# Wide key products, key sums one step behind them, value tiles spread over six chunks, and an output begun ahead of its normed rows

## The diff under test

The two key products of a query become one operation over 1024 columns, and its sum by head, one operation too, moves to the next step ahead of that step's product. The one-hot masks are made four at a time. GpSimd issues its key gathers after every second mask. Chunk 1 of the scan's rows gets a buffer of its own and is loaded at query 24. The value tiles 8 to 31 of the first half are gathered and multiplied in chunks 1 to 6 instead of 1 to 5. The scaled triangle that is the right-hand side of the decay sums (`segR`) is made by ScalarE in eight operations per chunk instead of by VectorE in one. The norm of the first six row tiles moves behind the results of chunk 7, and the attention half of the first output tile is multiplied ahead of the sample's scan and the normed rows. The state sums and two waits move accordingly.

```diff
-        prod = [XB[:, 8192 + 512 * n:8704 + 512 * n] for n in range(2)]
+        prod2 = XB[:, 8192:9216].rearrange("p (a n) -> p a n", a=2)
+        OH4 = QITf[:, 1024:1536].bitcast(BF16).rearrange("p (j s) -> p j s", j=4)
...
-        cvc = [XB[:, 8192:9216].rearrange("p (c r) -> p c r", c=8)] + [cv[:, :, n * P:(n + 1) * P] for n in range(1, NT)]
+        cvc = [a.rearrange("p (c r) -> p c r", c=8) for a in (XB[:, 8192:9216], QITf[:, 3072:4096])]
+        cvc += [cv[:, :, n * P:(n + 1) * P] for n in range(2, NT)]
...
+        VALUES_A = {2: 1, 3: 2, 5: 5, 6: 7}
+        VALUES_B = {1: 0, 3: 3, 4: 4, 5: 6}
+        GATHERED = {2: (2, 3), 3: (4,), 4: (5,), 5: (6, 7)}
...
+                    if q == 24:
+                        sp.dma_start(cvc[1], cv_rows[:, :, P:2 * P]).then_inc(s_conv_in[1], 16)
                 sp.wait_ge(s_key_sums, 2 * NS)
-                sp.dma_start(cvc[0], xbcs.rearrange("(c p) r -> p c r", p=P)[:, :, 0:P]).then_inc(s_conv_in[0], 16)
+                sp.dma_start(cvc[0], cv_rows[:, :, 0:P]).then_inc(s_conv_in[0], 16)
                 for n in range(done, NT):
                     block_io(n)
 
-                cv_rows = xbcs.rearrange("(c p) r -> p c r", p=P)
-                sp.dma_start(cv[:, :, P:3 * P], cv_rows[:, :, P:3 * P]).then_inc(s_conv_in[1], 16)
+                sp.dma_start(cvc[2], cv_rows[:, :, 2 * P:3 * P]).then_inc(s_conv_in[4], 16)
...
-                    for tile in (2 * u, 2 * u + 1) if u < 4 else (NG + u - 4,):
-                        gather(tile)
+                    for v in (u,) if u < 2 else (u - 1, u) if par else ():
+                        for tile in (2 * v, 2 * v + 1) if v < 4 else (NG + v - 4,):
+                            gather(tile)
...
-                    if 2 <= n < 2 + (LATE - 2 * NS - NG) // NG:
-                        for tile in range(2 * NS + NG * (n - 1), 2 * NS + NG * n):
+                    for u in GATHERED.get(n, ()):
+                        for tile in range(2 * NS + 4 * u, 2 * NS + 4 * u + 4):
                             gather(tile)
...
-                    if 2 <= n <= 5:
-                        values(2 * n - 3)
-                    if n == 6:
+                    if n in VALUES_A:
+                        values(VALUES_A[n])
+                    if n == NT - 1:
                         new_values(1)
                     chunk_b(n)
                     if n == 0:
                         probs_back()
                     for b in CARRIED.get(n, ())[0:1]:
                         carried_state(b, n)
-                    if 1 <= n <= 4:
-                        values(2 * n - 2)
+                    if n in VALUES_B:
+                        values(VALUES_B[n])
                     for b in CARRIED.get(n, ())[1:2]:
                         carried_state(b, n)
...
-                ssm_transposes(0)
-                ssm_transposes(1)
-                sample_b()
+                def behind_attention_part():
+
+                    ssm_transposes(0)
+                    sample_b()
+                    ssm_transposes(1)
+                    for j in range(4):
+                        ins = pe.transpose(ps[:, 2, j * P:(j + 1) * P], ST[:, j * P:(j + 1) * P], ident[:, :])
+                    ins.then_inc(s_final_T, 1)
+                    pe.wait_ge(s_w_out[1], 16)
+
+                pe.wait_ge(s_y_read, 2 * NT)
                 pe.wait_ge(s_state, 2 * NT - 1)
-                for j in range(4):
-                    ins = pe.transpose(ps[:, 2, j * P:(j + 1) * P], ST[:, j * P:(j + 1) * P], ident[:, :])
-                ins.then_inc(s_final_T, 1)
-                pe.wait_ge(s_w_out, 32)
+                pe.wait_ge(s_w_out[0], 16)
 
...
                     for k in range(KT):
+                        if k == 4 and p == 0:
+                            behind_attention_part()
                         if k == 4 and t < NT:
                             pe.wait_ge(s_ssm_T_out, p + 1)
                         if k == 4:
-                            if p < 4:
-                                new_states(2 * p)
+                            if 1 <= p <= 4:
+                                new_states(2 * p - 1)
                             if 1 <= p <= 4:
...
+                def seg_rhs(n):
+
+                    if n:
+                        act.wait_ge(s_seg, n)
+                    for h in range(H):
+                        nc.scalar.mul(segR[:, h, :], upto[:, :], Adt[:, n, h:h + 1]).then_inc(s_seg_in, 1)
+
                 act.wait_ge(s_norm_init, 1)
+                seg_rhs(0)
...
+                    if n + 1 < NT:
+                        seg_rhs(n + 1)
...
-                    for j, q in enumerate(quad(k)):
-                        V.tensor_scalar(OHn[j], iotab, slot31[:, q:q + 1], None, ALU.is_equal).then_inc(s_last_hot, 1)
-
-                def key_logits(q):
+                    at = NS // 2 * (k // 4)
+                    mine = slot31[:, at:at + 16].rearrange("p (j r) -> p j r", r=4)[:, :, k % 4:k % 4 + 1]
+                    V.tensor_tensor(OH4, iotab[:, None, :].to_broadcast([P, 4, 256]), mine.to_broadcast([P, 4, 256]),
+                                    ALU.is_equal).then_inc(s_last_hot, 4)
+
+                def key_product(q):
 
                     if q >= 2:
                         dve.wait_ge(s_q_row[q % 2], 16 * (q // 2))
                     if q:
                         dve.wait_ge(s_key_sums, 2 * q)
-                    for half in range(2):
-                        n = 2 * q + half
+                    for n in (2 * q, 2 * q + 1):
                         dve.wait_ge(s_G[n % NG], 16 * (n // NG + 1))
-                        V.tensor_tensor(prod[half], G[n % NG], qbc[q % 2], ALU.mult).then_inc(s_G_used, 1)
-                    for half in range(2):
-                        dve.wait_ge(s_G_used, 2 * q + half + 1)
-                        col = (half * NS + q) * H
-                        V.tensor_reduce(Lsb[:, col:col + H], prod[half].rearrange("p (h d) -> p h d", h=H), X_AXIS, ALU.add).then_inc(s_key_sums, 1)
+                    at = 512 * (2 * q % NG)
+                    V.tensor_tensor(prod2, hTf[:, at:at + 1024].rearrange("p (a n) -> p a n", a=2),
+                                    qbc[q % 2][:, None, :].to_broadcast([P, 2, AW]), ALU.mult).then_inc(s_G_used, 2)
+
+                def key_sum(q):
+
+                    dve.wait_ge(s_G_used, 2 * q + 2)
+                    V.tensor_reduce(Lsb.rearrange("p (a c) -> p a c", a=2)[:, :, q * H:q * H + H],
+                                    prod2.rearrange("p a (h d) -> p a h d", h=H), X_AXIS, ALU.add).then_inc(s_key_sums, 2)
...
+                    if 1 <= p <= NS:
+                        key_sum(p - 1)
                     if p + 1 in BIAS_STEPS:
                         last_hot(BIAS_STEPS.index(p + 1))
                     if p < NS:
-                        key_logits(p)
+                        key_product(p)
...
-                def seg_rhs(n):
-                    if n:
-                        dve.wait_ge(s_seg, n)
-                    V.tensor_tensor(segR, bc(Adt[:, n, :], P, P), upto[:, None, :].to_broadcast([P, H, P]), ALU.mult).then_inc(s_seg_in, 1)
-
-                seg_rhs(0)
...
-                seg_rhs(1)
                 chunk_operands(0)
                 for n in range(NT):
-                    if n + 2 < NT:
-                        seg_rhs(n + 2)
                     if n == 0:
                         sample_normalise()
                     if n + 1 < NT:
                         chunk_operands(n + 1)
                     if n == NT - 2:
+                        own_columns(0)
                         sample_rhs()
-                    if n == 5:
-                        own_columns(0)
                     if n == NT - 1:
                         sample_operands()
-                        ssm_norm(0)
                     chunk_results(n)
+                ssm_norm(0)
                 dve.wait_ge(s_state, 2 * NT - 1)
                 dve.wait_ge(s_y_gated, NT)
+                dve.wait_ge(s_new_values, 2)
...
-                ssm_norm(1)
...
+                ssm_norm(1)
...
```

More of the change, by code:

```diff
@@ L277, in build @@
         pstrip = KIT[:, 768:960].bitcast(BF16).rearrange("p (a c) -> p a c", a=3)
-        strip = [[QITf[:, 1024:1536], QITf[:, 2880:3392]], [QITf[:, 0:512], QITf[:, 512:1024]]]
+        strip = [[QITf[:, 1024:1536], WA[:, 0:512]], [QITf[:, 0:512], QITf[:, 512:1024]]]
         own = [KIT[:, 0:512], R2[:, 2560:3072]]
@@ L285, in build @@
         SMx = QITf[:, 2304:2880].rearrange("p (g s) -> p g s", g=2)
-        Pnew = QITf[0:NS, 3392:3648]
-        fmask = QITf[:, 3648:3904]
+        Pnew = WK[0:NS, 2048:2304]
+        fmask = KIT[:, 0:256]
         gateT = KIT[:, 256:768]
@@ L1664, in build @@
         s_g_ssm = sem("s_g_ssm")
-        s_w_out = sem("s_w_out")
+        s_w_out = [sem(f"s_w_out{n}") for n in range(2)]
         s_ssm_T = sem("s_ssm_T")
@@ L1678, in build @@
         s_q_row = [sem(f"s_q_row{n}") for n in range(2)]
```

(34 more changed lines are left out.)

## The computation

```python
# sample attention: 256 selected keys and values per query, from a paged cache
phys = page_table[bi, pidx // PAGE_SIZE]
ksel = jnp.where(in_past, cache_k[layer, phys, off], k_new[bi, nidx])
vsel = jnp.where(in_past, cache_v[layer, phys, off], v_new[bi, nidx])
logits = jnp.einsum('bthd,btkhd->bthk', q, ksel) * (HEAD_DIM ** -0.5) + bias
probs = jax.nn.softmax(logits, axis=-1)
out = jnp.einsum('bthk,btkhd->bthd', probs, vsel)
# scan, for each chunk of 128 rows
Lm = jnp.exp(segsum(Adt))
y_diag = jnp.einsum('bclhn,bcshn->bhcls', C, B) * Lm  @ X
states = decayed sum over chunks of B^T X
y = y_diag + C @ states * jnp.exp(A_cs)
# joined
ssm = rmsnorm((y + d_skip * xs) * silu(z), g_ssm)
out = jnp.concatenate([att, ssm], axis=-1) @ w_out
y_out = x + rmsnorm(out, g_post)
```

## Baseline

| | us |
| - | - |
| median of three runs | 1076.81 |
| profiled execution, its own time | 1074.81 |
| its span | 1073.0 |
| TensorE busy in the span | 972.9 |
| VectorE busy | 764.1 |
| ScalarE busy | 496.3 |
| GpSimd busy | 266.6 |

### Its profile

How to read it: one execution, slowest core, us unless ns; L and a number is a source line. 1 busy time by engine, 2 the same in 40 slices (tenths; PEclk the granted TensorE clock), 3 DMA queues, 4 the chain that set the end, 5 groups by cost and what they waited for, 6 DMA issues and landing times. The chain is left out here.

```text
span 1073.0 us, 13526 instructions
## 1 busy us (share of the span) xinstructions
PE 972.9 (91%) x4671; PEld 517.3 (48%) x4671; DVE 764.1 (71%) x1555; ACT 496.3 (46%) x876; POOL 266.6 (25%) x272
## 2 busy tenths in 40 slices
PE   5999988999999998998999986787898978899996
PEld 4775324444444444444444553355566645543443
DVE  3512677579988998999998448998898866833233
ACT  5322563448787887125454535654666222210102
POOL 0000000000000000005424238885664381224200
PEclk9999999999999998999999985888999998899999
DMA  9203102403131311124101358755445885437411
GB/s 307 86 4 110 69 11 93 157 20 121 40 111 40 103 58 52 59 92 176 41 21 50 98 145 265 237 164 145 128 129 172 272 294 180 153 105 231 147 59 44
DMA packets 66216, 128.46 MB, mean 120 GB/s; under 512 B 9348, under 2 KB 27196, under 8 KB 65636
## 3 DMA queue, kind: packets, MB, share of 16 engines
q1 hardware_dynamic: 54596, 85.28, 23.3%
q0 software_dynamic: 11552, 42.32, 13.0%
HBM read 103.23 MB, written 24.35 MB: 119 GB/s over the span
## 5 line engine op out<-in xcount | busy, mean ns | idle before, releaser
L896 PE MATMUL ps<-WA,hT 128*128 128x512 f32 x448 | 193.3, 593 | 0.3 <-ACTq L1155 0.3
L1430 DVE TENSOR_SCALAR_CACHE_REDUCE R<-scores,bracket 128x512 f16<-128x512 f32 (+4 forms) x160 | 151.9, 1009 | 1.1
L896 PEld LDWEIGHTS ps<-WA,hT 128*128 128x128 f32 x448 | 84.8, 190 | 106.2 <-issue 106.2
L680 POOL TENSOR_TENSOR WK<-WK,pt 128x512 f16<-128x512 f16 x32 | 48.2, 1517 | 352.5 <-DVE WK L1474 352.5
L1170 ACT ACTIVATE XB<-XB,bracket 32x4100 f16<-32x4100 f32 x32 | 118.7, 3709 | 13.9 <-DVE bracket L1425 13.9
L947 PE MATMUL ps<-hT,WA 128*128 128x512 f32 x256 | 114.8, 604 | 0.2 <-ACT XB L1186 0.2
L947 PEld LDWEIGHTS ps<-hT,WA 128*128 128x128 f32 x256 | 48.4, 194 | 58.8 <-issue 58.7
L1793 POOL DMA_INDIRECT hT<-in_cache_k,row_index x64 | 69.3, 1083 | 10.6 <-issue 8.7
L746 PE MATMUL ps<-WA,hT 128*128 128x296 f32 x256 | 66.1, 417 | 0.3 <-DMA WA<-in_w_in 0.3
L1857 PE MATMUL ps<-WA 64*128 64x512 f32 (+3 forms) x192 | 48.5, 618 | 16.0 <-DVE nmx L2408 15.2
L2331 DVE TENSOR_TENSOR XB<-hT,QIT 128x512 f32<-128x512 f32 x64 | 56.7, 923 | 8.2 <-DMA hT<-in_cache_k,row_index 4.5
(11 more groups left out here) (397 smaller groups left out, 1745.5 us busy)
## 6 DMA issues: line engine op xcount, KB each, us to landing
WA<-in_w_in SPq DMA_DIRECT2D x7, 2048.0 KB, 8.3
XB<-in_x_prompt SPq DMA_DIRECT2D x16, 512.0 KB, 6.1
QIT<-out_proj SPq DMA_DIRECT2D x32, 256.0 KB, 4.0
out_proj<-QIT SPq DMA_DIRECT2D x28, 256.0 KB, 2.0
XB<-out_proj SPq DMA_DIRECT2D x6, 1024.0 KB, 9.8
xbc_t<-R SPq DMA_DIRECT2D x8, 528.0 KB, 2.9
out_y_prompt<-R SPq DMA_DIRECT2D x8, 512.0 KB, 2.9
XB<-xbc_t SPq DMA_DIRECT2D x1, 2560.0 KB, 12.0
```

Source lines behind the costliest of these rows:

```text
L680: nc.gpsimd.tensor_tensor(OBV[par][:, 1, :, :].rearrange("p c (b t) -> p c b t", t=TD), OB[par].rearrange("p c (b t) -> p c b t", t=TD), p ...
L896: ins = pe.matmul(ps[0:m, n % 3, :], hT[:, k, t * P:t * P + m], W[:, buf, k, :], start=(k == 0), stop=(k == KT - 1))
L1430: V.tensor_scalar(junk[:, offs[n]:offs[n] + L], SC[:, offs[n]:offs[n] + L], mid[:, k:k + 1], None, ALU.is_ge, ALU.add, accum_out=cnt[:, k: ...
```

## On the chip

Run time went down by 1.6%.

The changed kernel takes 1059.2 us as the median of four runs (1057.6 to 1061.18), the kernel before 1076.09 us beside it: a ratio of 0.9844, with a 95% interval from 0.9807 to 0.9881. It is faster by 17 us. Its profiled execution spans 1055.8 us, against 1073.0 us before.

What follows compares the result with a forecast made beforehand. VectorE has the most work in attention and value gathers pace the middle chunks. The gains sum to 24 to 25 us; less overlaps, 19 us come off 1076.8, giving 1058 us (1046 to 1069 us).

Steps and rivals of the forecast that it cites:

- attention: Sample attention, 645 to 826 us: fewer, wider VectorE operations and masks save 11 us, of which some 8 reach the end.
- the decay operand: Scan chunks: the 1.22 us right-hand side leaves VectorE, which sets the pace in about four chunks; 4 us.
- chunk 1: Scan start: chunk 1 comes from memory before attention ends, so most of a 5.81 us transfer leaves the chain; 3 to 4 us.
- the hand-over: Scan to output: 4.06 us of normed rows move behind the last chunk's results while TensorE runs half an output tile; 4 us.
- the scan's gathers: Middle chunks: value gathers pace the chain, with waits of 4.09 and 6.75 us; spreading them gives back about 5 us.
- overlaps: Whole kernel: overlaps between the gains cost some of the 24 to 25 us sum, leaving 19 us.
- The stretching of the products: Key products in attention: something stretches their 923 ns mean; that part, 64 times 0.25 us, stays.
- the worse side: Product stretching doubles (16 us more), ScalarE delays exponentials 1 us per chunk, later gathers cost the rest; near 1083 us; slower: 0.04.

## Afterwards

### Why the time was right and most of its terms were not

The forecast was 1058 us (1046 to 1069 us), the measured median 1059.2 us. The total came out by luck, because errors cancelled: attention was taken too high by some 5 us, the decay operand by 4, chunk 1 and the hand-over by some 2 each, and the scan's gathers too low by 7 to 8 us; the 5 to 6 us taken off the sum for overlaps covered the rest.

**The main cause of the gain is the spreading of the gathered value tiles over six chunks.** With it alone undone the changed kernel takes 1072.24 us instead of 1059.2 us, so 13 of the 17 us are its own, and no run of the one is as short as any run of the other. Before, GpSimd issued eight gathers and one multiplication per chunk; at a distance of 1.25 us and with 1.05 us for the multiplication that is about 11 us, 12 us in the trace, where some gathers take longer; and a chunk without waiting takes 9 to 10.6 us on TensorE. TensorE stood still for tiles, and the chunks 4 to 6 took 42.82 us. Now chunks 3 and 4 ask for four gathers each, the waits for tiles (7.6 us) are gone, and the three chunks take 30.45 us.

- *Value gathers pace the middle chunks, and spreading them gives back about 5 us.* The mechanism was right, the size was not: 12.4 us in chunks 4 to 6. The forecast took the lengths of two transfers in the chain (4.09 and 6.75 us) for waits; TensorE's own waits for tiles were five, 7.6 us in all. And the term left out what followed them. After a wait of 2.95 us the matmuls of the kernel before ran at about twice their time for some 9 us (3.59 us for a group that takes 1.88 us); the six groups of matmuls behind the wait, each against the same group at full clock, lost 4.3 us together. The granted clock of 885 to 895 us was 0.51 there, TensorE's lower level (1.2 GHz), and 1.00 in the changed kernel (2.4 GHz). Not each wait does this: behind one of 2.52 us the same group of matmuls kept its 1.06 us.
- *The right-hand side of the decay sums leaves VectorE: 4 us.* This failed. With that operation put back on VectorE the kernel took 1058.92 us against 1059.2 us. VectorE did not set the chunks' pace: it stood idle before that very operation in five of the eight chunks, for 18.5 us in all (9.81 us in one), and waited there for TensorE. On ScalarE the eight small operations take 2.34 us where VectorE needed 1.22 us, and in chunk 1 TensorE waited that long for them.
- *Of 11 us saved on VectorE in attention, some 8 reach the end.* This failed at the step from VectorE's saving to the end. VectorE's work fell by 14.6 us, but attention by 3.0 us in the profile, and only 1.9 us separate it from the same kernel with the old key work, where three kernels with the same attention differ by 1.5 us. The forecast looked at VectorE alone; GpSimd was busy for 34 of 40 us in the first half of attention, and the gathers that it issues cost time there: when half of the key gathers were left out, that half of attention became 7.2 us shorter with the wide operations and 4.2 us with the narrow ones. The wide operations also stretch GpSimd's own: its masks went from 770 to 947 ns. That explains a part, as the wide form was then ahead by 3.5 us in the first half instead of 0.5 us. Over the whole of attention it was ahead by 9.5 us (179.63 against 189.13 us), but the rest of that arose in the second half, where GpSimd has less to do, for a reason that is not shown. Where all of VectorE's saving went stays open.
- *The stretching of the products, 64 times 0.25 us, stays; on the worse side it doubles.* It did neither: the wide product has a mean of 1400 ns against a shortest of 1218 ns, 32 times 0.18 us or 5.8 us in all, instead of 16 us. But GpSimd's 56 masks of 256 columns became longer by 0.177 us each, 9.9 us in all, about what the products lost; two more profiles with this attention show means of 892 and 965 ns for these masks.
- *Chunk 1 loaded during attention: 3 to 4 us.* Chunks 0 and 1 became 1.7 us shorter. The transfer left the chain as forecast, but where TensorE had waited 3.13 us for it, it now waited 0.43 and 2.34 us for ScalarE's multiplications. The 1.7 us are nearly all clock: the decay sums of chunk 1, right behind the wait, took 1.98 us instead of 3.57 us. In the three kernels that issue gathers after every mask they took 3.5 to 3.7 us behind the same wait, and the two chunks 15.1 to 15.2 us, as before the change. With the multiplications on VectorE the two chunks were 2.9 us shorter than before (12.26 against 15.19 us).
- *Half an output tile ahead of the normed rows: 4 us.* The stretch from the sample's transposes to the end became 1.3 us shorter (161.81 to 160.51 us). The half tile took 9.04 us at a granted clock of 0.83; with the decay operand back on VectorE it took 7.11 us, and the stretch was 2.7 us shorter than before (159.11 us). What this part gives alone was not tried.

Why the two engines stretch each other: in these rows VectorE's operations become longer when they read two operands from SBUF, the on-chip memory in which the tiles lie. From 655 to 735 us the wide products took 1218 to 2217 ns, and the issue of a gather on GpSimd 948 to 1812 ns; the sums, with one operand, stayed between 1208 and 1216 ns. The delay goes both ways. A gather issued at 710.15 us, while a wide product was running until 711.08 us, took 1.77 instead of 0.95 us: 0.82 us more, of the 0.93 us that the product still had to run. The product at 718.90 us, the longest, started while GpSimd was at work on its masks. The Trainium skill says on its page "SBUF — State Buffer", section "SBUF: two separate sides", that a VectorE operation with two operands in SBUF and a GpSimd operation that reads SBUF contend for one shared pair of ports as an exclusive lock: whichever starts first holds it for the whole instruction, and the other blocks. The traces agree with it in these numbers.

### What to carry to other kernels

Price a wait for a transfer with what follows it: add the matmuls behind it that ran at the lower clock, here 4.3 us beside 7.6 us of waiting. Before you count a saving on the busiest engine, look for the next one in the same window; here GpSimd was busy for 34 of 40 us, and 2 to 3 of 14.6 us came through. Where one engine issues the gathers, compare their issue time per stage (8 times 1.25 us) with the stage's own length, and spread them until it fits.

### What was not expected of the hardware

Wider operations on VectorE made GpSimd's own longer: a pair of masks took up to 2.46 us where 1.41 us is enough, a gather's issue up to 1.8 us instead of 0.95 us, and this did not change when the gathers were no longer issued in fours (a mean of 968 ns for a mask, 770 ns before the change). Sums with one operand were not touched (1208 to 1216 ns from 655 to 735 us). And the matmuls behind the same wait of 2.34 us at the scan's start ran at either level of the clock: 1.98 us in three kernels, 3.5 to 3.7 us in three others, those with gathers after every mask.
